# A mixture-of-experts tail: the final combine replaced by an accumulating DMA of each expert block

## The edit

In the second layer only: `output_odd` stores x to the output itself. `route` builds for each block, beside the row list, the list of shares, by widening the same matmul; unused places of a block get the row number 8192. In `experts` VectorE evicts both halves of y and multiplies them by the share of the row and by the gate row; GpSimd adds the block to the output by an indirect DMA with accumulation, leaving out rows beyond 1023. GpSimd does this after the fetch of the block after next in its own order, and there is no store on ScalarE. `combine` is gone.

```diff
@@ output_odd
-                    sp.dma_start(k.x_d[i * P:(i + 1) * P, :], x[i % 2][:, :]).then_inc(x_out[i % 2], 16)
+                    sp.dma_start(k.out[0, i * P:(i + 1) * P, :], x[i % 2][:, :]).then_inc(x_out[i % 2], 16)
@@ route
+                if l == 1:
+                    step(ts(tok_f[:, :], tok_f[:, :], -float(NO_ROW), None, ALU.add))
                 for j in range(2):
-                    b = in_block[:, j * nt:(j + 1) * nt, :]
+                    b = in_block[:, j * nt:(j + 1) * nt, 0:most]
+                    if l == 1:
+                        step(tt(in_block[:, j * nt:(j + 1) * nt, most:], b, bc(k.weight[:, j, 0:nt], 2, most), ALU.mult))
...
+                if l == 1:
+                    step(ts(k.rows[:, :], ps_slots[:, 0:most], float(NO_ROW), None, ALU.add))
+                    step(ts(k.slots[:, :], k.rows[:, :], NO_ROW - 1, None, ALU.bitwise_and))
+                    step(nc.vector.tensor_copy(k.shares[:, :], ps_slots[:, most:]))
+                else:
+                    step(nc.vector.tensor_copy(k.slots[:, :], ps_slots[:, :]))
@@ experts, GpSimd
+                def take_share(n):
+
+                    nc.gpsimd.tensor_tensor(share[:, :], k.shares[:, bass.ds(within(n, most), 1)], zero[:, :], ALU.add).then_inc(share_ready, 1)
+
+                def add_rows(n):
+
+                    for i in range(2):
+                        pool.wait_ge(y_read[i], n + 2)
+                    nc.gpsimd.tensor_tensor(row[:, :], k.rows[:, bass.ds(within(n, most - 1), 1)], nil[:, :], ALU.add).then_inc(row_ready, 1)
+                    pool.wait_ge(row_ready, 1)
+                    pool.sem_clear(row_ready)
+                    pool.indirect_dma_start(k.out[0, :, :], bass.IndirectOffsetOnAxis(row[:, 0:1], 0), y[:, :], None,
+                                            bounds_check=SEQ - 1, oob_is_err=False, compute_op=ALU.add).then_inc(S["y_out"], 16)
+                    take_share(n + 1)
...
+                def turn(n, head, at_last):
+                    fetch(n + 1)
+                    if last and not isinstance(n, int):
+                        add_rows(n - 1)
...
                 for_experts(pool, one)
+                if last:
+                    add_rows(count[0] - 1)
@@ experts, ScalarE
                 def lowered(n):
+                    if last:
+                        return
...
                 def store(n):
+                    if last:
+                        return
@@ experts, VectorE
                 def lowered(n):
+                    if last:
+                        dve.wait_ge(share_ready, n + 1)
+                        for i in range(2):
+                            c = slice(i * 512, i * 512 + 512)
+                            dve.wait_ge(y_full[i], n + 1)
+                            if not i:
+                                dve.wait_ge(S["y_out"], 16 * n + 16)
+                            nc.vector.scalar_tensor_tensor(y[:, c], ps_y[i][:, :], share[:, 0:1], gate2[:, c], ALU.mult, ALU.mult).then_inc(y_read[i], 1)
+                        return
@@ the program
             moe(nc, k, keep, 1, t, LT)
-            combine(nc, k, 1, LT)
```

More of the change, by code:

```diff
@@ L53 @@
 WIN_ROWS = 8
+NO_ROW = 1 << 13
 def max_blocks(tiles):
@@ L2388, in moe @@
     k.slots = keep.enter_context(nc.sbuf_tensor(f"slots{l}", [P, max_blocks(nt) + 1], I32))
+    if l == 1:
+        k.rows = keep.enter_context(nc.sbuf_tensor("rows", [P, max_blocks(nt) + 1], I32))
+        k.shares = keep.enter_context(nc.sbuf_tensor("shares", [P, max_blocks(nt) + 1], F32))
     with Phase(nc, f"mw{l}") as ph:
@@ L2439, in route @@
         base = ph.sb("base", [P, 2, nt])
-        in_block = ph.sb("in_block", [P, 2 * nt, most])
+        tables = 1 + l
+        in_block = ph.sb("in_block", [P, 2 * nt, tables * most])
         in_lane = ph.sb("in_lane", [P, 2 * nt, P])
@@ L2447, in route @@
         ps_before, ps_total = ph.ps("ps_before", [P, nt * NE]), ph.ps("ps_total", [P, NE])
-        ps_slots = ph.ps("ps_slots", [P, most])
+        ps_slots = ph.ps("ps_slots", [P, tables * most])
         consts_in, bias_in, aff_done, chain_v = ph.sem("consts_in"), ph.sem("bias_in"), ph.sem("aff_done"), ph.sem("chain_v")
@@ L2550, in _ @@
                 step(tt(base[:, :, :], dest[:, :, :], within[:, :, :], ALU.subtract))
-                step(tt(in_block[:, :, :], bc(base[:, :, :].rearrange("p j t -> p (j t)"), 2, most), bc(block_no[:, :], 1, 2 * nt), ALU.is_equal))
+                step(tt(in_block[:, :, 0:most], bc(base[:, :, :].rearrange("p j t -> p (j t)"), 2, most), bc(block_no[:, :], 1, 2 * nt), ALU.is_equal))
                 step(nc.vector.tensor_copy(tok_f[:, :], tok[:, 0:nt]))
+                if l == 1:
+                    step(ts(tok_f[:, :], tok_f[:, :], -float(NO_ROW), None, ALU.add))
                 for j in range(2):
-                    b = in_block[:, j * nt:(j + 1) * nt, :]
+                    b = in_block[:, j * nt:(j + 1) * nt, 0:most]
+                    if l == 1:
+                        step(tt(in_block[:, j * nt:(j + 1) * nt, most:], b, bc(k.weight[:, j, 0:nt], 2, most), ALU.mult))
                     if j:
@@ L2563, in _ @@
                 dve.wait_ge(slots_full, 1)
-                step(nc.vector.tensor_copy(k.slots[:, :], ps_slots[:, :]))
+                if l == 1:
+                    step(ts(k.rows[:, :], ps_slots[:, 0:most], float(NO_ROW), None, ALU.add))
[3 more added lines that the diff above has]
+                    step(nc.vector.tensor_copy(k.slots[:, :], ps_slots[:, :]))
                 if part:
@@ L2625, in experts @@
         y = ph.sb("y", [P, D])
+        last = l == 1
+        if last:
+            gate2, share, zero, row = ph.sb("gate2", [P, D]), ph.sb("share", [P, 1]), ph.sb("zero", [P, 1]), ph.sb("row", [P, 1], I32)
+            gate_in, share_ready, row_ready = ph.sem("gate_in"), ph.sem("share_ready"), ph.sem("row_ready")
         ps_x = [ph.ps(f"ps_x{i}", [P, 4, P]) for i in range(2)]
@@ L2671, in _ @@
             def _(sp):
+                if last:
+                    sp.dma_start(gate2[:, :], k.mod_d[l, 0, G2 * D:(G2 + 1) * D].partition_broadcast(P)).then_inc(gate_in, 16)
                 def one(e, p):
@@ L2705, in _ @@
                 fetch(0, True)
+                if last:
+                    nc.gpsimd.memset(zero[:, :], 0.0).then_inc(S["at_ready"], 1)
+                    pool.wait_ge(S["at_ready"], 1)
+                    pool.sem_clear(S["at_ready"])
+                    take_share(0)
+                    for i in range(2):
+                        pool.wait_ge(y_read[i], 1)
+                    pool.dma_start(k.spare_d, y[0:1, :]).then_inc(S["y_out"], 16)
                 count = [None]
+                def turn(n, head, at_last):
+                    fetch(n + 1)
+                    if last and not isinstance(n, int):
+                        add_rows(n - 1)
                 def one(e, p, n):
-                    count[0] = per_block(pool, e, lambda n, head, at_last: fetch(n + 1))
+                    count[0] = per_block(pool, e, turn)
                 for_experts(pool, one)
+                if last:
+                    add_rows(count[0] - 1)
                 pool.wait_ge(S["x_in"], 16 * count[0] + 16)
@@ L2777, in one @@
                     return per_block(act, e, turn)
-                for i in range(2):
-                    act.wait_ge(y_read[i], 1)
-                act.dma_start(k.spare_d, y[0:1, :]).then_inc(S["y_out"], 16)
+                if not last:
+                    for i in range(2):
+                        act.wait_ge(y_read[i], 1)
+                    act.dma_start(k.spare_d, y[0:1, :]).then_inc(S["y_out"], 16)
                 split_gu(0, 0, 0)
@@ L2845, in _ @@
                 nc.vector.memset(y[:, 512:], 0.0).then_inc(y_read[1], 1)
+                if last:
+                    dve.wait_ge(gate_in, 16)
                 split_gu(0, 0, 0)
@@ L2916, in _ @@
                 lower(total[0] - 1, NE - 1)
[L2919 to L2971, removed]
```

## The computation

```python
def moe_ffn(h, router_w, router_b, w_gate, w_up, w_down):
    ...
    def expert_block(args):
        xb, e = args
        return (jax.nn.silu(xb @ w_gate[e]) * (xb @ w_up[e])) @ w_down[e]

    y = lax.map(expert_block, (buf.reshape(n_blocks, MOE_BLOCK, d), blk_e)).reshape(-1, d)
    return jnp.zeros_like(h).at[tok_s].add(y[dest] * gate_s[:, None])
...
            f_lat = moe_ffn(h2_lat.reshape(b * s, d), router_w, router_b, moe_w_gate[l], moe_w_up[l], moe_w_down[l]).reshape(b, s, d)
        x_lat = x_lat + g2 * f_lat
    return x_lat
```

## Baseline

| | before |
|---|---|
| time, median of 3 | 2907.97 us (2906.57 to 2912.14) |
| the profiled execution | 2903.73 us, span 2902.0 us |
| TensorE busy | 2385.0 us, 82% |
| VectorE busy | 1562.3 us, 54% |
| ScalarE busy | 996.1 us, 34% |
| GpSimd busy | 587.7 us, 20% |
| DMA moved | 546.15 MB, mean 188 GB/s |
| granted TensorE clock, mean | 0.896 |

### One profiled run, no edit

One profiled execution on the slowest core, in us unless ns is written; L12 is line 12 of the kernel. 1 busy time (PEld: TensorE's weight loads), 2 busy tenths in 40 slices (PEclk: granted clock), 3 DMA queues, 4 the chain that ended last, 5 costly groups with the idle time before them and its releaser, 6 DMA issues. The chain is left out here.

```text
span 2902.0 us, 31608 instructions
## 1 busy us (share of the span) xinstructions
PE 2385.0 (82%) x10611; PEld 1768.9 (61%) x10612; DVE 1562.3 (54%) x2095; ACT 996.1 (34%) x1313; POOL 587.7 (20%) x577
## 2 busy tenths in 40 slices
PE   4399969888896559999995778994997848999991
PEld 0278845555564148888884666763665736888770
DVE  2245554344341345755572878974773246577755
ACT  1122234233232034644452321113652115466541
POOL 0233413552211010000000434311312321000002
PEclk8599979999898679999998888996998968999995
DMA  9311054566451967767653763336862346687946
GB/s 384 118 41 48 23 168 146 160 191 167 115 140 41 397 233 270 260 245 276 232 201 148 241 231 108 110 97 176 208 150 87 118 178 234 232 318 278 349 158 253
DMA packets 314163, 546.15 MB, mean 188 GB/s; under 512 B 112717, under 2 KB 157507, under 8 KB 307908
## 3 DMA queue, kind: packets, MB, share of 16 engines
q1 hardware_dynamic: 202288, 396.60, 39.5%
q0 software_dynamic: 24880, 85.56, 8.5%
q10 hardware_dynamic: 86884, 62.57, 7.0%
HBM read 432.88 MB, written 126.46 MB: 193 GB/s over the span
## 5 line engine op out<-in xcount | busy, mean ns | idle before, releaser
L2798 DVE TENSOR_TENSOR ex_gu_lo<-mw_gu,ex_gu_hi 128x2048 fp32r<-128x2048 f32 x128 | 287.3, 2288 | 82.6 <-ACT ex_gu_hi L2718 82.0
L2718 ACT ACTIVATE ex_gu_hi<-mw_gu 128x2048 fp32r<-128x2048 f32 x128 | 237.5, 1910 | 132.3 <-DVE ex_y L2845 126.3
L1794 PE MATMUL at_ps_o<-at_pT,at_v_one 128*128 128x512 f32 x336 | 178.0, 611 | 9.4 <-ACT at_total L1569 9.4
L2872 PE MATMUL ex_ps_g<-ex_gu_hi,ex_xT_hi 128*128 128x512 f32 x408 | 169.7, 416 | 15.4 <-DVE ex_xT_lo L2798 10.2
L2694 POOL TENSOR_TENSOR ex_at<-slots,ex_nil 128x1 int32<-128x1 int32 x53 | 16.6, 314 | 802.9 <-PE ex_ps_x L2866 802.5
L2872 PE MATMUL ex_ps_y<-ex_d_hi,ex_hT_hi 128*128 128x512 f32 x408 | 166.5, 408 | 9.1 <-DVE ex_d_lo L2798 7.7
L2798 DVE TENSOR_TENSOR ex_d_lo<-mw_d,ex_d_hi 128x2048 fp32r<-128x2048 f32 x64 | 143.8, 2288 | 53.3 <-ACT ex_d_hi L2718 53.3
L1557 ACT ACTIVATE at_pT<-at_ps_s 128x512 f32<-128x512 f32 x168 | 99.4, 594 | 209.9 <-PE at_ps_s L1787 209.6
L2872 PE MATMUL ex_ps_g<-ex_gu_lo,ex_xT_hi 128*128 128x512 f32 x408 | 164.8, 404 | 0.0
L2872 PE MATMUL ex_ps_g<-ex_gu_hi,ex_xT_lo 128*128 128x512 f32 x408 | 164.7, 404 | 0.0
L2872 PE MATMUL ex_ps_y<-ex_d_hi,ex_hT_lo 128*128 128x512 f32 x408 | 162.0, 397 | 0.0
(11 more groups left out here) (497 smaller groups left out, 5750.1 us busy)
## 6 DMA issues: line engine op xcount, KB each, us to landing
mw_gu<-in_moe_w_gate SPq DMA_DIRECT2D x32, 2048.0 KB, 10.8
mw_gu<-in_moe_w_up SPq DMA_DIRECT2D x32, 2048.0 KB, 15.7
mw_d<-in_moe_w_down SPq DMA_DIRECT2D x32, 2048.0 KB, 7.6
y_d<-ex_y ACTq DMA_DIRECT2D x51, 512.0 KB
mod_mod_w<-in_ada_w SPq DMA_DIRECT2D x24, 1024.0 KB, 11.0
ro_mod_w<-in_ada_w SPq DMA_DIRECT2D x24, 1024.0 KB, 19.2
y_d<-at_zero POOLq DMA_DIRECT2D x36, 512.0 KB, 5.5
edge_d<-rows_d ACTq DMA_DIRECT2D x64, 160.0 KB, 2.9
```

Source lines behind the costliest of these rows:

```text
L1794: nc.tensor.matmul(ps_o[:, :], v_one[:, kt, g:g + 2, :].rearrange("p a d -> p (a d)"), pT[u % 3][:, :], start=(u == plan.first[i, g]), sto ...
L2718: nc.scalar.activation(dst, src, ACT.Copy).then_inc(sem, 1)
L2798: sub = lambda dst, a, b, sem: nc.vector.tensor_tensor(dst, a, as_f32(b), ALU.subtract).then_inc(sem, 1)
L2872: mm = nc.tensor.matmul(out, a[:, c, :], b[:, c, cols], start=(c == 0 and j == 0), stop=(c == chunks - 1 and j == 2))
```

## Measured

The edit cost 2.8% of the run time.

| | before | after |
|---|---|---|
| time, median | 2907.27 us (2901.62 to 2912.14, 4 runs) | 2986.03 us (2983.32 to 2992.57, 4 runs) |
| span of the profiled execution | 2902.0 us | 2985.3 us |
| first gather of the second layer's experts to the last scaled or copied result | 2391.6 to 2845.2: 453.6 us | 2397.9 to 2971.9: 574.0 us |
| from there to the end | 56.8 us | 13.4 us |

The ratio is 1.0275 (95% interval 1.0248 to 1.0301): slower by 79 us, outside the range. The end became 43.4 us shorter, the expert loop 120.4 us longer. Routing takes 1.2 us more (from its first VectorE step to the first gather, 2361.3 to 2391.6 before, 2366.4 to 2397.9 after). The other 5.1 us between the two spans lie ahead of routing, in work that the change doesn't touch; the starts of that step differ by up to 9 us among all profiled kernels here.

What follows compares the result with a forecast made beforehand. TensorE was taken as the loop's limit (426.9 us busy in 445.0, 19.3 us a block). 2908 less 47 net at end and routing, plus 32 in the loop, gave 2893; predicted 2892 us, range 2858 to 2935.

Steps and rivals of the forecast that it cites:

- The end: After the last block: store, gathers and vector work give way to one accumulating DMA of 5 to 6 us, removing 49 us.
- Routing: Before the second layer's experts: a few small VectorE steps more, about 2 us, leaving a net gain of 47 us.
- The cycle: Expert loop: the next fetch waits for the previous result's copy; 15.2 to 19.3 us a block before the read-modify-write.
- the add's own share: Expert loop: read-modify-write ahead of the gather in the same queue, estimated at 2 to 4 us.
- gather, issue to landing, with the add ahead of it: Expert loop: gather of 4.3 to 8.4 us, plus 2 to 4 us for the read-modify-write ahead of it.
- transposes of x: Expert loop: the transposes after the gather, taken as 1 us of the cycle.
- transposes done to result scaled: Expert loop: wait from the old fetch point (2821.8) to the copy of the previous result (2828.7), 6.9 us.
- result scaled to next gather issued: Expert loop on GpSimd: about 2 us for row and issue, plus 1 us for the fetch's index.
- the 0.7 us that VectorE takes for ScalarE's half: Expert loop: VectorE also takes ScalarE's half of the result, 0.7 us a block, mostly hidden.
- The mixing: Expert loop: quiet blocks lose nothing, blocks with weights loading lose 2 to 4 us; counted as 1.4 us a block, 32 in all.
- Quiet blocks hide it: Expert loop: only blocks whose weights are being loaded lose time, 2 to 4 us; if all is hidden, 2861 us.
- The rival that was named: Expert loop: accumulating DMA of 6 us or more under load costs 4 us a block, 92 in all: 2953 us; slower 0.3.

## Looking back

### Why the prediction was wrong

**The main cause.** GpSimd adds the result of block n-1 before it fetches x for block n+2, and the wait for that result comes after the transposes of block n+1. So every gather starts only when the newest result is scaled, and result, add, gather, transposes and down product run one after another, in a closed cycle. The loop of the second layer went from 453.6 to 574.0 us. With the add moved one block later in GpSimd's order, and nothing else of the change undone, the kernel took 2868.4 us instead of 2986.0, and the loop 454.8 us. In the kernel before, the plain store of the result, moved from ScalarE to the same place in GpSimd's order, made it 51 us slower (2958.4 against 2907.3).

**The end, right in kind, over-estimated.** The forecast was that 49 us of combine go. From the last result to the end the kernel took 56.8 us before and 13.4 after, so 43.4 went; the last add was issued at 2973.3 and the program ended 12.0 us later, where 5 to 6 us were allowed. The add itself landed after 6.6 us; the 5.4 us from there to the end were in no term.

**Routing, right.** It was forecast to take 2 us more; it took 1.2 us more.

**The cycle was seen, and mis-sized: this is the step that failed.** The forecast named this very chain and put it at 15.2 to 19.3 us before the add's own share, 17 to 23 with it, and charged 1.4 us a block, 32 us in all. It measured 25.0 us a block against 19.7 before (453.6 / 23), 5.2 us more, and cost 120.4 us. By terms, measured over the turns of the kernel after:

| term | forecast, us | measured, us |
|---|---|---|
| gather, issue to landing, with the add ahead of it | 6.3 to 12.4 | 8.6 median (4.2 to 10.1) |
| transposes of x | 1 | 1.03 to 1.98, the longer at the low clock |
| transposes done to result scaled | 6.9 | 6.4 to 8.3 |
| result scaled to next gather issued | about 3 | 4.1 to 7.5 |

The gather was inside its bounds. The other three terms were taken from rows of an undisturbed kernel and did not hold in the new one. The eight transposes, 1.03 us in every block but the first of the kernel before, follow an idle wait now and took 1.96 us or more in 13 of 24 blocks. The 6.9 us were counted from ScalarE's copy of the first half of the transposes (from the end of the last one it was 6.5), in a block with no split of weights in that place and with no later gather to issue (the last gather of the kernel before went out at 2805.4). Where VectorE splits the next weights before it takes the result, the time was 7.6 us already before (2804.1 to 2811.7) and 8.3 us after (2809.6 to 2817.9): the 0.7 us that VectorE takes for ScalarE's half, forecast as mostly hidden, lie in the cycle there. The last term missed most. It holds three small operations and two DMA issues on GpSimd; it took 4.1 to 4.2 us where VectorE was free (for instance 2894.8 to 2898.9), and 6.0 to 7.5 us in 14 of 21 turns (for instance 2817.9 to 2824.3), where GpSimd's operations met VectorE's weight split.

**The mixing failed too.** "Quiet blocks hide it" was wrong: TensorE waited for x in 20 of 23 blocks, 99.5 us. The slack was over-sized as well: the forecast compared the cycle with 19.3 us a block, the loop's mean with its start, its end and one long stall (24.6 us from 2706.0 to 2730.6), but an undisturbed block of the kernel before takes TensorE 18.1 us (its transposes started at 2785.0 and 2803.1). A cycle longer than that sets the pace almost everywhere, in quiet blocks too.

**The clock, left out.** The forecast had no term for it. The granted clock of the loop fell from 0.96 to 0.90, and the same 1940 matmuls were busy 461.3 us instead of 428.9. With the add moved one block later it was 0.96 again, with 429.4 us. One turn of the kernel after shows it. The granted clock was 1.00, the higher level (2.4 GHz, 512 columns in 0.23 us), while TensorE was busy, until 2802.7. After 5 us without work it was 0.50, the lower level (1.2 GHz): the transposes took 1.98 us instead of 1.03 and the first products started 0.42 to 0.57 us apart. From 2811 on it was 1.00 again. So waiting cost twice; how much of the 32 us of longer busy time lies in the cycle was not taken apart. The windows before the wait, behind it and later (columns: us, PE, PEld, DVE, ACT, POOL busy, clock, DMA share, GB/s), and the timeline of TensorE behind the wait, where the pace is that of the starts:

```profile
2798.00:2802.30 4.30, 4.30 (x20) 3.43 (x19) 3.13 (x3) 3.42 (x2) 1.53 (x2) 1.00 0.76 216
2807.60:2810.80 3.20, 3.14 (x12) 2.85 (x13) 1.20 (x2) 1.73 (x3) 0.00 (x0) 0.50 1.02 384
2811.00:2815.00 4.00, 4.00 (x18) 3.23 (x18) 2.90 (x2) 2.87 (x2) 0.00 (x0) 1.00 1.05 394
```

```profile
2807.66 1.97 PE L2935 MATMUL ex_ps_x<-ident,ex_x 128*128 128x128 f32 x8 [4.95 <-DMA ex_x<-h_d,ex_at]
2809.28 0.78 PE L2941 MATMUL ex_ps_y<-ex_d_hi,ex_hT_hi 128*128 128x512 f32 x1
2809.85 0.63 PE L2941 MATMUL ex_ps_y<-ex_d_lo,ex_hT_hi 128*128 128x512 f32 x1
2810.28 0.63 PE L2941 MATMUL ex_ps_y<-ex_d_hi,ex_hT_lo 128*128 128x512 f32 x1
...
2811.32 0.40 PE L2941 MATMUL ex_ps_y<-ex_d_hi,ex_hT_lo 128*128 128x512 f32 x1
2811.55 0.39 PE L2941 MATMUL ex_ps_y<-ex_d_hi,ex_hT_hi 128*128 128x512 f32 x1
```

The Trainium skill, in "TensorE: Matmul & The Clock Gate", section "What's actually happening", states that the array falls back to 1.2 GHz after idling and returns to 2.4 GHz once it is kept busy. The trace agrees, with 0.43 us between starts behind the wait and 0.23 us later.

**The rival that was named had the wrong cause.** The forecast's slower case (2953 us) blamed an accumulating DMA of 6 us or more. Its condition came true, as the add landed after 6.4 us in median, and the kernel became slower by more than that case allowed; but the slow landing is not what made it so. Written plainly instead of accumulated, with the sum left out, the rows landed after 3.4 us and the kernel still took 2967.6 us: accumulation is worth 18 of the 79 us. With the add one block later it landed after 8.7 us and the kernel was faster than before. The copy of the shares between add and fetch is worth 21 us (2964.8 with it moved behind the fetch). These two sizes were each taken out of the closed cycle alone and need not add up; with the cycle open both operations are still there and the loop is as long as before.

Between the loop with a plain store in that place (500.9 us) and that of the whole change (574.0) lie 73 us. If the two terms just named are simply added, they make 35 of it (15.6 and 19.5 us in the loops of their traces). The remaining 38 (row index, indirect instead of contiguous store, both halves on VectorE, and what the lower clock adds) were not taken apart.

### What to carry to other kernels

When an in-order engine gets a second duty with its own wait, list its waits in order and follow each back: if the new wait stands ahead of the engine's prefetch and depends on the consumer of that prefetch, the prefetch is gone, whatever the new duty itself costs. Put it one iteration later instead; here that turned 79 us lost into 39 us won. Size a closed cycle with durations as they will be in it (queue behind another DMA, engines after idling, small operations held by a neighbour), and compare it with the time of one undisturbed block, not with the loop's mean.

### What the runs showed of the hardware

GpSimd's 128x1 operations, 0.19 us alone, took up to 2.24 us beside VectorE's 2.29 us subtractions of two SBUF operands: each one in these traces that met such a subtraction ended 0.04 to 0.05 us after it. The Trainium skill says so in "SBUF — State Buffer", section "SBUF: two separate sides": the pair of ports that the two engines share is "an exclusive lock, not a bandwidth split", taken also by a VectorE operation with two SBUF inputs against a GpSimd operation that reads SBUF. The trace agrees, and shows a price on the critical path: 21 us for one such operation a block.

An indirect accumulating DMA of at most 128 rows of 4 KB landed after 6.4 us in median, against 3.4 us for the same scatter without accumulation, and kept GpSimd 1.59 us against 1.00. Order mattered for both: issued behind the add, a gather took 8.6 us in median, issued ahead of it 6.6 us, and the add then took 8.7 us instead of 6.4.
